# A decoder layer on eight cores: first norm's statistics in four parts with early scaling, and the attention's half-array matmuls ordered key block by head

## The diff under test

The squares are summed in four parts of four chunks, after the modulation columns 2, 3, 4 and 5, and into banks 0 to 2. The first unit's chunks are spread over `c == 7` to `c == 15` by a table, and VectorE scales the chunks of a `c` before it takes up that `c`'s columns. In the attention, scores, exponentials, bias products, weighted sums and denominators go through the key blocks outside and the two head groups inside, and the two exponential buffers belong to the head groups; the engine that multiplies a tile is chosen as before.

```diff
+    SUMS_AT = {2: 0, 3: 4, 4: 8, 5: 12}
+    KCS = {7: (0, 1), 8: (2, 3), 9: (4, 5), 10: (6, 7), 11: (8, 9), 12: (10, 11), 13: (12,), 14: (13,), 15: (14, 15)}
...
+                if c in SUMS_AT:
+                    e.wait_ge(*at("const", 0))
+                    for tb, (b0, b1) in enumerate(TB1):
+                        if c == 2:
+                            K.bank(("st", 0, tb), tb)
+                        for kc in range(SUMS_AT[c], SUMS_AT[c] + 4):
+                            e.wait_ge(*at("sq_a", (0, kc)))
+                            o = e.matmul(banks[tb][:, 0:b1 - b0], ones, hT[:, kc, b0:b1], start=kc == 0, stop=kc == 15)
+                        if c == 5:
+                            o.then_inc(*up("stat", (0, tb)))
                 if c == 7:
-                    e.wait_ge(*at("const", 0))
-                    e.wait_ge(*at("sq_a", (0, 15)))
-                    for tb, (b0, b1) in enumerate(TB1):
-                        b, before = K.bank(("st", 0, tb), 6 + tb % 2)
-                        e.wait_ge(*K.empty(before))
-                        for kc in range(NCH):
-                            o = e.matmul(banks[b][:, 0:b1 - b0], ones, hT[:, kc, b0:b1], start=kc == 0, stop=kc == 15)
-                        o.then_inc(*up("stat", (0, tb)))
...
-                if c >= 8:
-                    for kc in (2 * c - 16, 2 * c - 15):
-                        e.wait_ge(*at("h_a", (0, kc)))
...
+                for kc in KCS.get(c, ()):
+                    e.wait_ge(*at("h_a", (0, kc)))
+                    for tb, (b0, b1) in enumerate(TB1):
+                        for part in "gu":
+                            key = ("f1", part, 0, 0, tb)
+                            o = e.matmul(banks[K.held[key]][:, 0:b1 - b0], tiles[part][:, kc, :], hT[:, kc, b0:b1],
+                                         start=kc == 0, stop=kc == 15)
...
         def scores(v, n):
-            for p in range(2):
-                for kb in range(2):
+            for kb in range(2):
+                for p in range(2):
...
-            for p in range(2):
-                for kb in range(2):
+            for kb in range(2):
+                for p in range(2):
                     e.matmul(banks[bo][p * 64:(p + 1) * 64, :], vS[:, n + kb, p * 64:(p + 1) * 64], pt[p][kb],
                              start=kb == 0, stop=kb == 1, tile_position=(0, p * 64))
-                for kb in range(2):
+            for kb in range(2):
+                for p in range(2):
                     o = e.matmul(banks[bd][p * 64:(p + 1) * 64, :], ones[:, 0:64], pt[p][kb],
                                  start=kb == 0, stop=kb == 1, tile_position=(0, p * 64))
...
-                    if i or p:
-                        before = (v, n, 0, kb) if p else ((i - 1) // 8, (i - 1) % 8, 1, kb)
+                    if i or kb:
+                        before = (v, n, p, 0) if kb else ((i - 1) // 8, (i - 1) % 8, p, 1)
                         e.wait_ge(*at("pt_p" if by_pool(*before) else "pt_d", before))
-                    e.activation(out=e_t[kb], in_=banks[b], func=AF.Exp, scale=8.0).then_inc(*up("ex", key))
+                    e.activation(out=e_t[p], in_=banks[b], func=AF.Exp, scale=8.0).then_inc(*up("ex", key))
...
+            def scaled(ch):
+                if ch >= 2:
+                    e.wait_ge(*at("h_a", (0, ch - 2)))
+                e.wait_ge(*at("modp", ch))
+                e.scalar_tensor_tensor(out=(tmpA, tmpB)[ch % 2], in0=xT[:, ch, :], scalar=a_v[0][:, ch:ch + 1], in1=rstd,
+                                       op0=ALU.mult, op1=ALU.mult).then_inc(*up("nt_d", (0, ch)))
+
+            for c in range(7):
                 pair(c)
             e.wait_ge(*at("rs", (0, 2)))
-            e.wait_ge(*at("modp", 7))
-            for c in range(8, NCH):
+            for c in range(7, NCH):
+                for ch in KCS[c]:
+                    if ch < 15:
+                        scaled(ch)
                 pair(c)
-                if c == 15:
-                    e.wait_ge(*at("modp", 15))
-                for ch in (2 * c - 16, 2 * c - 15):
...
+            scaled(15)
```

## The computation

```python
D_MODEL = 2048; SEQ = 8192; D_FF = 5632; N_HEADS = 16; N_KV_HEADS = 2; HEAD_DIM = 64; WINDOW = BLK = 128

def reference(x, c, w_ada, b_ada, ...):
    mod = (silu(c) @ w_ada + b_ada).reshape(B, 9, 1, D)
    h = rms_norm(x, g_ffn1) * (1 + mod[:, 1]) + mod[:, 0]
    x = x + 0.5 * mod[:, 2] * swiglu(h, w_ffn1_gu, w_ffn1_down)

    h = rms_norm(x, g_mix) * (1 + mod[:, 4]) + mod[:, 3]
    u_pool, q, k, v, ga, gb = split(h @ w_in)
    y_pool = multiscale_pool(u_pool, pool_mix) * pool_scale @ w_pool_up
    y_attn = swa_sink_attention(q, k, v, ...) @ w_attn_up   # blocks of 128 queries, 256 keys,
                                                            # T5 bias, one sink logit per head
    x = x + mod[:, 5] * ((sigmoid(ga) * y_pool + sigmoid(gb) * y_attn) @ w_o)

    h = rms_norm(x, g_ffn2) * (1 + mod[:, 7]) + mod[:, 6]
    x = x + 0.5 * mod[:, 8] * swiglu(h, w_ffn2_gu, w_ffn2_down)
    return x
```

## Where the time went without the edit

| | |
|---|---|
| Time, median of 3 runs | 2856.49 us (2854.27 to 3184.15) |
| The profiled execution | 2854.01 us, span 2852.5 us (cores 2846.0 to 2852.5) |
| TensorE busy | 2657.6 us, 93% |
| VectorE, ScalarE, GpSimd busy | 1401.1 us (49%), 624.7 us (22%), 808.1 us (28%) |
| Share of the chain that ended last | TensorE 90%, VectorE 3%, ScalarE 2%, DMA 2%, issue 2% |
| 104 to 168 us | TensorE busy 37.45 us of 64, granted clock 0.67, DMA share 1.03, 170 GB/s |
| 1300 to 1360 us | TensorE busy 41.15 us of 60, VectorE 35.53, GpSimd 32.05, granted clock 0.91 |
| 1360 to 1420 us | TensorE busy 41.85 us of 60, VectorE 38.96, GpSimd 31.39, granted clock 0.80 |

### Profiler output for the unedited kernel

One profiled execution on the slowest core, in us unless ns is written; L12 is line 12 of the kernel. 1 busy time (PEld: TensorE's weight loads), 2 busy tenths in 40 slices (PEclk: granted clock), 3 DMA queues, 4 the chain that ended last, 5 costly groups with the idle time before them and its releaser, 6 DMA issues.

```text
span 2852.5 us, 42764 instructions; the slowest of 8 cores (2846.0 to 2852.5 us)
## 1 busy us (share of the span) xinstructions
PE 2657.6 (93%) x14435; PEld 1350.6 (47%) x14435; DVE 1401.1 (49%) x2299; ACT 624.7 (22%) x812; POOL 808.1 (28%) x649
## 2 busy tenths in 40 slices
PE   0489999999999999997699999989999999999999
PEld 0256666666666665453233333434444444444444
DVE  0221666666666665625624455252255555555554
ACT  1343333333333311655410000143000000000000
POOL 1157667666666730005510000000000000000000
PEclk9889999999999999999899999999999999999999
DMA  9998778787888863242234343436444444454442
GB/s 213 181 148 145 132 130 140 130 138 133 134 137 137 134 103 60 38 95 32 38 52 78 64 81 60 82 60 103 71 78 66 82 75 78 70 89 74 68 81 119
DMA packets 76529, 280.27 MB, mean 98 GB/s; under 512 B 8608, under 2 KB 9248, under 8 KB 76064
## 3 DMA queue, kind: packets, MB, share of 16 engines
q0 software_dynamic: 71136, 257.46, 54.2%
q1 hardware_dynamic: 5184, 20.07, 2.0%
HBM read 526.53 MB, written 8.39 MB: 188 GB/s over the span
## 4 chain that ended last, share of the span: by engine, by line
PE 90%; DVE 3%; issue 2%; ACT 2%; DMA 2%; another core or an unknown queue 1%; SPq 0%; POOL 0%; DVEq 0%; ACTq 0%; POOLq 0%
PE ps L397 45%; PE ps L373 27%; PE ps L592 8%; PE ps L596 4%; PE ps L466 4%; DMA xT_s<-xT 1%; PE ps L348 1%; ACT hT L678 0%; PE ps L361 0%; DVE sumA L1022 0%; DVE tmpA L892 0%; PE ps L335 0%; ACT hT L664 0%; ACT hT L658 0%
## 5 line engine op out<-in xcount | busy, mean ns | idle before, releaser
L397 PE MATMUL ps<-hT,ring 128*128 128x384 bf16 (+1 forms) x6944 | 1312.1, 348 | 9.8 <-ACT hT L678 9.8
L914 DVE SCALAR_TENSOR_TENSOR xT_s<-ps,der,xT_s 128x384 f32<-128x384 f32 (+1 forms) x1712 | 1031.0, 671 | 82.5 <-PE ps L373 81.6
L397 PEld LDWEIGHTS ps<-hT,ring 128*128 128x128 bf16 x6944 | 679.8, 98 | 611.4 <-issue 15.7
L373 PE MATMUL ps<-act,ring 128*128 128x384 bf16 (+2 forms) x3520 | 681.7, 347 | 0.0
L935 DVE TENSOR_TENSOR act<-sg,ps 128x384 bf16<-128x384 f32 (+1 forms) x220 | 133.6, 608 | 837.2 <-PE ps L397 792.7
L1137 POOL TENSOR_TENSOR acc<-prod,acc 128x2048 f32<-128x2048 f32 x98 | 443.5, 4526 | 154.0 <-ACT prod L707 153.5
L373 PEld LDWEIGHTS ps<-act,ring 128*128 128x128 bf16 x3520 | 339.6, 98 | 308.9 <-issue 0.2
L719 ACT ACTIVATE sg<-ps 128x384 f32<-128x384 f32 (+1 forms) x220 | 116.9, 533 | 1412.4 <-PE ps L397 1412.0
L1127 POOL DMA_DIRECT2D ring<-w_f_gu x176 | 94.7, 538 | 518.5 <-PE ps L397 359.4
L592 PE MATMUL ps<-hT,ring 128*128 128x512 bf16 x1024 | 233.1, 381 | 3.3 <-ACT mixedT L798 3.0
L707 ACT ACTIVATE prod<-ring,scf 128x2048 f32<-128x2048 bf16 x105 | 209.7, 1997 | 44.1 <-POOL acc L1137 43.9
(11 more groups left out here) (104 smaller groups left out, 953.3 us busy)
## 6 DMA issues: line engine op xcount, KB each, us to landing
ring<-w_f_gu POOLq DMA_DIRECT2D x176, 512.0 KB, 7.4
ring<-w_ada POOLq DMA_DIRECT2D x144, 512.0 KB, 10.1
ring<-w_f_down POOLq DMA_DIRECT2D x88, 512.0 KB, 6.6
xT_s<-xT SPq DMA_DIRECT2D x16, 576.0 KB, 41.5
ring<-w_ga POOLq DMA_DIRECT2D x16, 512.0 KB, 5.2
ring<-w_up POOLq DMA_DIRECT2D x16, 512.0 KB, 6.7
ring<-w_gb POOLq DMA_DIRECT2D x16, 512.0 KB, 5.1
ring<-w_o POOLq DMA_DIRECT2D x16, 512.0 KB, 6.7
```

The lines of the kernel that those rows point to most:

```text
L373: o = e.matmul(banks[b][:, 0:n], t[:, m * 128:(m + 1) * 128], src, start=i == 0, stop=i == len(parts) - 1)
L397: o = e.matmul(banks[b][:, 0:n], tiles[part, j][:, kc, :], hT[:, kc, b0:b1], start=kc == 0, stop=kc == 15)
L914: e.scalar_tensor_tensor(out=xT[:, m, b0:b1], in0=banks[b][:, 0:b1 - b0], scalar=gate_v[gate][:, m:m + 1], in1=xT[:, m, b0:b1], op0=ALU.mu ...
```

## On the chip

The edit hardly moved the run time (-0.44%).

The changed kernel takes 2841.52 us (median of 20 runs) against 2855.84 us (median of 20), 14.3 us less; the ratio is 0.9956, with a 95% interval of 0.994 to 0.9973. The profiled execution took 2839.03 us, its span is 2837.4 us (cores 2834.1 to 2837.4; before 2846.0 to 2852.5). "First full feed-forward matmul" is the first matmul of the second gate and up unit, that is, the moment at which the first norm is over and TensorE has matmuls back to back.

A forecast was written before the change was run, and what follows sets the result against it. The prediction took full weight-tile queues to bound the start and VectorE's normalization most of the attention. From 2856.5 us it took 15 for the start and 2 for the attention: about 2839 us, 8 in 10 between 2831 and 2850.

The forecast's parts named there:

- The queue keeps part of what TensorE gains: First norm: TensorE alone would finish the first unit 27 us earlier, but full load queues let 14 to 16 us be kept.
- Its own terms: First norm's chain: about 8 us off by statistics in parts, some 3.2 of each 7.9 us step by early scaling.
- the spent lead in tiles: Weight loads after the start: the lead in loaded tiles is used up, at no later cost, as the load rate falls.
- 14 to 16 us kept at the start: First norm to feed-forward: work resumes near 152 to 154 us, against first full matmuls at 168.22 before.
- the count of landings: Weight queue: the next gate tile, 38th, lands at 151 us, the up tile, 39th with 30.0 MB, at 154.
- The clock at the start of the full matmuls: Start of the full feed-forward matmuls: the prediction named no clock effect there and gave it no size.
- About 8 us from the statistics in parts: First norm: only the last quarter of the 48 statistics matmuls stays behind the last square, about 8 us off the chain.
- The strongest way to the other side: First norm and attention: late ring slots dry the queues some 15 us more, attention adds waits; near 2864 us, no separate chance.
- 2 us in the attention from halves side by side: Attention, sixteen steps: halves running side by side shorten bursts of about 1.6 us by 0.2 to 0.3, 2 us counted.
- a start term of 15 us: First norm's stage: the 15 us subtracted in the sum, from the 14 to 16 us kept of 27.
- an attention term of 2 us: Attention: the 2 us subtracted in the sum, for shorter bursts on sixteen steps.

## Looking back

### Why the prediction was right, and which of its steps were not

The main cause of the 14.3 us is the early scaling of the first norm's chunks, cut short by the queue of weight tiles. With the first norm's part alone (statistics in four parts and early scaling) the kernel took 2845.59 us against 2857.92 beside it, with the attention's new order alone 2853.22. With early scaling alone, the statistics left as they were, the first full feed-forward matmuls (those of the second gate and up unit, behind the first norm) began at 154.6 us, against 165.8 us before and 156.1 us with the whole change; with the statistics in parts alone they began at 162.0 us.

- **The queue keeps part of what TensorE gains: right.** The prediction held that TensorE alone would be done with the first unit at 141 us but would have to wait for tiles. (Its own terms, 8 us and 3.2 us in each of seven or eight steps, give 135 to 138 us and not 141; nothing hangs on it, as the queue's time takes its place.) In the changed kernel TensorE waits for modulation tiles from 113 us on, is done with that unit at 150.2 us and stands 7.05 us for the next gate tile. When three tiles were moved behind that gate tile, full matmuls began at 150.9 us on the mean of the cores, without that wait: 5.2 us earlier than in the changed kernel, and 6.4 us earlier than with the first norm's part alone (157.3 us), in whose trace the loads ran about as fast. That the spent lead in tiles costs nothing later held as well: 8.0 us are left at the first down projection, 8.7 at the attention.
- **14 to 16 us kept at the start: too much, it was 9.7 (11.0 from the slowest core before to the slowest after, 168.2 to 157.2).** The step that failed is the count of landings, that the 38th tile is there when 38 tiles' bytes have moved (29.5 MB, forecast for 151 us). By the slices of the changed kernel those bytes had moved at 151 us as well, but the gate tile was waited for until 157.2 us, when 30.5 MB had moved: 1.0 MB, mostly of later tiles, had moved before this one was complete. That core is the extreme one. On the 32 cores of the four kernels in which TensorE waited for this tile as the 38th, the matmuls began 3.3 to 6.6 us behind those bytes, with 0.6 to 1.1 MB more moved (0.8 MB or 4.7 us on the mean of the changed kernel), one to two tiles' worth. The Trainium skill, "DMA: Bandwidth & Descriptors", section "Two DMAs through the same engine are not ordered", says that nothing orders transfers across the 16 engines; the 0.6 to 1.1 MB are in line with that, though no run here looked at single engines. The rest of the miss is that 168.2 us was the slowest core's start; the mean of the cores was 165.8.
- **The clock at the start of the full matmuls: missed.** At the first down projection only 8.0 of the 9.7 us are left. TensorE begins its full matmuls, behind the 7 us wait, at the half level of its clock and stays there longer than before. These windows (us, TensorE busy, weight loads, VectorE, ScalarE, GpSimd, granted clock, DMA share, GB/s) are first the changed kernel's:

```profile
157.00:161.00 4.00, 3.76 (x12) 1.75 (x13) 0.00 (x0) 1.66 (x1) 2.77 (x2) 0.50 1.03 175
161.00:165.00 4.00, 4.00 (x23) 2.28 (x22) 0.00 (x0) 0.83 (x2) 3.44 (x1) 0.87 1.02 170
```

  then those of before, where full matmuls begin at 168.0 us:

```profile
164.00:168.00 4.00, 3.78 (x12) 1.75 (x13) 0.05 (x1) 2.62 (x4) 0.00 (x0) 0.50 1.00 170
168.00:172.00 4.00, 4.00 (x21) 2.19 (x20) 1.11 (x2) 4.00 (x4) 1.58 (x3) 0.78 0.99 142
```

  Before, the half level (1.2 of 2.4 GHz) lay mostly under the last twelve matmuls of the first unit; now more of it lies under full ones. At the full clock one of them takes 0.16 us (125 in 20 us). The first 95 full matmuls took 17.95 us in place of 15.2, the first 191 before 31.86 in place of 30.6; on the mean of the cores the first 95 took 2.4 us too long after the change and 0.7 before, which accounts for the 1.7 us lost between 9.7 and 8.0. The wait itself is not all of it: in the kernel with three tiles moved behind the gate tile, where TensorE goes from the unit into the full matmuls without a wait, they still took 1.7 us too long. So some 1.0 of the 1.7 us comes without any wait; what sets it is not shown.
- **About 8 us from the statistics in parts, as the first of two gains: no gain of its own.** With early scaling the queue sets the start with or without it: full matmuls began 4.7 and 4.0 us behind the moment at which 29.5 MB had moved with it (156.1 and 157.3 us), 4.2 us without it (154.6). Without early scaling it brought 3.8 us, full matmuls at 162.0 us, since the first scaling then began only 4.1 us earlier (99.5 us against 103.6), behind a pair of columns whose tiles were not there sooner. The strongest way to the other side, slots freed late and queues running dry, did not come: the DMA share stays full throughout.
- **2 us in the attention from halves side by side: about the size, but not that mechanism.** The bursts did not shorten: four score matmuls take 0.54 us and the eight of weighted sums and denominators 0.99 to 1.00 us, in either order. Four full-array matmuls of that width take 0.86 us (16 in 3.45 us), so halves overlapped in both orders alike. The Trainium skill, "TensorE: Matmul & The Clock Gate", section "Part 3: Packing small matmuls — row/col tiling", has matmuls in different parts of the array run at once; the trace agrees on that, and shows that alternating them is worth next to nothing here: with the weighted sums put back to one half after the other the stage grew by 0.3 us over its sixteen bursts. The stage shortened all the same, by 2.5 to 3.5 us: its mean is 150.8 to 152.1 us in the three kernels with the old order and 148.5 to 148.9 in the five others. With the new order only in the two of the sixteen steps that take the first query block it took 148.8 us. There VectorE's two products come together, and its normalization, for which TensorE waits, comes 1.0 us sooner in the second such step: 4.36 to 4.38 us of waiting on all 40 cores with the new order there, 5.39 to 5.41 on all 24 with the old. The rest is, as far as traced, matmuls that run for less time at the half level of the clock. From the end of that wait to the next weighted sums TensorE took 7.5 to 7.6 us on all 40 cores, and 7.6 to 8.9 with the old order; where the old order had the short value, the long stretch ahead (from weighted sums to weighted sums, behind the wait before this one) took 17.6 to 17.8 us in place of 16.1 to 16.7. That stretch and the one with the wait together took 31.0 to 32.2 us with the new order and 33.5 to 34.2 with the old, on every core, so this share, some 1.5 us, goes with the order too; why it does is not shown.

The sum came out at 2839 us for 2841.5, and that is in part luck: a start term of 15 us that was worth 9.7 at the full matmuls and 8.7 by the attention met an attention term of 2 us that was worth 3.5, and the slowest core gained 2.5 us more than the mean (15.1 against 12.6).

### What to carry to other kernels

When a stage has full DMA queues, work out the place in the queue of the first tile that the next stage needs, and let that set the forecast; shortening two things on the engines then gives the gain of one. Count the landing of a tile with what is in flight behind it (one to two tiles' worth here, 4 us), and look at the granted clock where full matmuls would begin sooner: here 1.7 of 9.7 us went there. Before moving tiles to relieve a queue, look for the relay that feeds on them: here 0.5 us of slack turned into a wait of 15.2 us.

### What the runs showed that was not expected

- The ScalarE and GpSimd relay of the first gate's modulation, 6.8 us per tile and nowhere on the chain before the change, is through 0.5 us before TensorE needs it. When it started some 17 us later, at 178.23 us in place of 161.56, TensorE waited 15.2 us on every core, and the kernel took 20.7 us more than the changed one.
- Reordering two of sixteen attention steps gave all that reordering sixteen gave: a stage of 148.8 us against 148.6, and 152.1 before.
- Matmuls on halves of the array overlapped just as well when the two of one half came one behind the other: four in 0.54 us, 2.5 times the 0.216 us of one full-array matmul, where four one behind the other would take 0.86 us.
